# One step of a hybrid diffusion backbone: the adaLN modulation gathered by selection matmuls instead of transposes

## The chip, the cores and the metric

The kernel runs on one core of a Trainium2 chip. The metric is the device time of one execution in microseconds (us); lower is better.

## The reference, cut to what matters

Two streams of 128 tokens with 1024 features (context and latent tokens) go through two layers, and each sub-layer is modulated by vectors computed from a conditioning vector. Those vectors are what the change is about:

```python
def _modulation(cvec, ada_w, ada_b):
    m = jax.nn.silu(cvec) @ ada_w + ada_b          # (1, 1024) @ (1024, 6144)
    return jnp.split(m[:, None, :], 6, axis=-1)

for l in range(DEPTH):                             # DEPTH = 2
    sh1p, sc1p, g1p, sh2p, sc2p, g2p = _modulation(c_ctx[None, :], ada_w[l], ada_b[l])
    sh1s, sc1s, g1s, sh2s, sc2s, g2s = _modulation(c, ada_w[l], ada_b[l])
    hp = _rmsnorm(xp, norm1_w[l]) * (1 + sc1p) + sh1p
    hs = _rmsnorm(xs, norm1_w[l]) * (1 + sc1s) + sh1s
    ...                                            # mixer: layer 0 a gated recurrence (HGRN2), layer 1 attention
    xp = xp + g1p * op
    ...                                            # norm2, mixture of 64 experts, gate 2
```

Everything is fp32. There are 2 layers x 6 vectors = 12 parts, each for two conditioning vectors (c_ctx and c).

## The kernel before, in words

Activations are kept transposed: feature 8p + k of a stream is on partition p in chunk k. `mod[:, l, j, k, s]` holds part (l, j) in the same layout, for the streams s = 0, 1. `cond_act` holds silu(cond) with 32 columns per chunk k, two of them used and the others zero, so that it can be the 32-column weights of a matmul that fills one of four column groups of TensorE's array.

The weights of ada, of the recurrence's input projection (`in`) and of the attention's (`qkv`) come through five rooms of 2 MB in SBUF (`stage`). SyncE (SP) issues load n + 5 when the matmuls of load n are done. An ada part is two loads (halves). Before, a half is half of the input features for all 1024 outputs of its part: four chunks k, and for each of them four matmuls of 256 output columns, one in each column group, into PSUM bank 7 (columns 0 to 255). The two halves accumulate. Then `modulation` on VectorE (DVE) transposes bank 7 in 32x32 blocks into `mod_rows`, adds `ada_b`, writes `mod`, and for j = 1 and 4 makes the gain of a norm from it.

The order of the work is written out by hand in `ROUNDS`. Parts 0 and 1 (four halves) are made at the start, ahead of the first norm. Then there are 13 rounds; a round is (projection block b, recurrence items `middle`, items `end`, number of ada halves). Rounds 0 to 9 have a block b of kind f_fw, f_bw, q, v, gate (twice, for the head groups 0 and 1). On TensorE (PE) a round is: first half of the projection, the middle items, second half, the first ada half, the end items, the second ada half. Rounds 0 and 1 have one half each, rounds 2 to 9 two, rounds 10 and 11 one, round 12 none; rounds 10 to 12 have no block. Items are the steps of the recurrence of a head group: DECAY (none on PE), 0 to 2 (score levels), 3 (masked scores times values, keys turned), 4 (sums of squares, first state), 5 (keys of the other direction turned), 6 (second state), 7. On DVE a round is: middle items, `modulation` of the part that was finished in the round before, end items, the projection's own work; on ScalarE (ACT): middle and end items, then the projection's activation. An item 0 to 3 runs DVE (differences), ACT (exponentials), DVE (products), PE (scores). After round 12 come the output projection (`project_out`), the experts of layer 0, attention, and the experts of layer 1.

`copy` (L507) is an ACT activation Copy; `mm` (L1229) issues every matmul, so nearly all of PE has line L1229. The constants come as one table in two loads: the first columns (to `C_MASKF`) early on ACT's queue, the rest on SP's behind the first five stage loads; PE waits for the latter (`s_table`) ahead of round 0. In front of the first norm `h`, PE waits chunk by chunk.

Of the kernel before, what the change touches and what calls it, by code (L numbers as in the profile page):

```python
# [26 lines left out]
P = 128  # L27
D = 1024
K = D // P
T = 128  # L30
NT = 2 * T
# [15 lines left out]
C_ID, C_MASKF, C_MASKB, C_BEFORE, C_IOTA, C_WIN, C_WNEG, C_FLIP, C_END = np.cumsum(  # L47
    [0, 128, 128, 32, 128, 4 * SLOTS, 128, 128, 128]).tolist()


def shape_constants():
# [7 lines left out]
    c[:, C_IOTA:C_IOTA + 4 * SLOTS] = np.arange(4 * SLOTS)[None, :]  # L59
    start = np.clip(np.arange(GRID_W) - WIN_C // 2, 0, GRID_W - WIN_C)  # L60
# [8 lines left out]
def build(nc, io):  # L69
    ctx = ExitStack()  # L70
    with ctx:
# [106 lines left out]
        mod_rows = sc(2 * K * 32, (2, K, 32))  # L178
# [27 lines left out]
        before = consts[:, C_BEFORE:C_BEFORE + P]  # L206
        window = consts[:, C_WIN:C_WIN + P]
# [15 lines left out]
        ada_ps, mod_turned, mod_done = sem("ada_in_psum"), sem("mod_turned"), sem("mod_done")  # L223
# [82 lines left out]
        def stage_source(what):  # L306
            if what[0] == "ada":
                _, l, j, half = what
                src = io["ada_w"][l, :, j * D:(j + 1) * D].rearrange("(p k) n -> p k n", p=P)
                return src[:, half * K // 2:(half + 1) * K // 2]  # L310
# [10 lines left out]

        def stage_room(n):

            room = stage[rooms[n]]
            if stages[n][0] == "ada":
                return room.rearrange("p k n -> p (k n)").rearrange("p (k n) -> p k n", n=D)
            return room
# [33 lines left out]
        def _(sp):  # L361
# [5 lines left out]
            def load_stage(n):  # L367

                sp.dma_start(stage_room(n), stage_source(stages[n])).then_inc(stage_in[rooms[n]], 16)  # L369
# [131 lines left out]
        def _(act):  # L501
# [31 lines left out]

            act.wait_ge(s_small, SMALL)
# [9 lines left out]
            norm_root(0)  # L544
            norm(0, mod[:, 0, 0])
# [78 lines left out]
            for b, middle, end, _, _ in ada_rounds():  # L624
                for g, item in middle + end:
                    recur(g, item)
                if b is not None:
                    project(b)

# [147 lines left out]
        def _(dve):  # L777
# [35 lines left out]
            def modulation(n):  # L813

                l, j = parts[n]
                dve.wait_ge(ada_ps, 2 * n + 2)
                if n >= 2:
                    dve.wait_ge(mod_done, n - 1)
                dve.transpose(mod_rows[:, n % 2],  # L819
                              psum[:, 7, 0:NT].rearrange("p (q k) -> p k q", k=K))\  # L820
                   .then_inc(mod_turned, 1)
                dve.wait_ge(mod_turned, n + 1)
                dve.tensor_tensor(mod[:, l, j], mod_rows[:, n % 2, :, 0:2],
# [889 lines left out]
```

## Time and profile before

| | |
|---|---|
| Time, median of 3 runs | 1610.09 us (1609.21 to 1611.94) |
| The profiled execution's own time | 1611.94 us |
| Its span | 1610.1 us |
| PE busy | 1539.9 us (96% of the span), 13231 matmuls |
| DVE, ACT busy | 474.3 us (29%), 444.6 us (28%) |
| Mean granted TensorE clock | 0.977 |
| DMA | 510.53 MB, mean 317 GB/s |

The span runs from the first to the last instruction of one execution under the profiler; the time is that of the same execution as the device reports it. "Busy" is the time in which at least one instruction of the engine runs. In a row, PE is TensorE's matmul and PEld its weight load; a mean duration of a matmul holds its way through the array, so back-to-back matmuls are spaced closer than their mean. "Granted clock" is the clock that the chip's throttle allows TensorE, 1.00 for 2.4 GHz and 0.50 for 1.2 GHz.

### The profile page before, as it was taken

The numbers are of one execution on the slowest core, as the hardware profiler recorded it, in microseconds if no ns is written. First come the engines' busy times: TensorE is split into PE (matmuls) and PEld (weight loads), VectorE is DVE, ScalarE is ACT, GpSimd is POOL, SyncE is SP. The second block draws the span as 40 slices with busy tenths as digits, with TensorE's granted clock in tenths as the row PEclk, the third lists the DMA queues.
The fourth block names the chain that finished last, engine by engine and source line by source line (L and its number), as shares of the span: only waits on it lengthen the run. The fifth ranks groups of instructions, "written<-read, shape, count | busy, mean of one in ns | idle before, by whom it ended". The sixth has DMA issues, their size and how long they took to land.

```text
span 1610.1 us, 30773 instructions
## 1 busy us (share of the span) xinstructions
PE 1539.9 (96%) x13231; PEld 1108.2 (69%) x13231; DVE 474.3 (29%) x869; ACT 444.6 (28%) x1031; POOL 19.8 (1%) x25
## 2 busy tenths in 40 slices
PE   4999999899999999999998998899999999999996
PEld 3868768577667676767666858667676767676664
DVE  2144451612222222222223133522222222222224
ACT  3124231422222222222322022412223232223223
POOL 0000000200000000000000000200000000000000
PEclk8999999799999999999998999899999999999998
DMA  9987876469999999999995414539999999999970
GB/s 340 378 331 280 326 303 241 183 252 378 392 383 384 390 380 389 381 388 384 386 387 131 157 51 159 208 152 371 390 381 386 381 394 377 390 381 393 383 313 27
DMA packets 117826, 510.53 MB, mean 317 GB/s; under 512 B 11256, under 2 KB 19600, under 8 KB 85008
## 3 DMA queue, kind: packets, MB, share of 16 engines
q1 hardware_dynamic: 112544, 506.23, 80.8%
q10 hardware_dynamic: 5232, 3.57, 0.7%
q8 instruction: 39, 0.64, 0.2%
q14 instruction: 11, 0.09, 0.0%
HBM read 506.63 MB, written 3.15 MB: 317 GB/s over the span
## 4 chain that ended last, share of the span: by engine, by line
PE 92%; DVE 3%; ACT 2%; DMA 1%; SPq 1%; issue 0%; DVEq 0%; ACTq 0%
PE psum L1229 90%; DMA arena<-in_table 1%; PE psum L1538 1%; ACT arena L507 1%; SPq L369 1%; DVE arena L795 0%; DVE arena L843 0%; ACT arena L530 0%; ACT arena L736 0%; ACT L518 0%; PE psum L1685 0%; SPq L365 0%; DVE arena L797 0%; DVE arena L1122 0%; DVE arena L1118 0%
## 5 line engine op out<-in xcount | busy, mean ns | idle before, releaser
L1229 PE MATMUL psum<-arena 128*64 128x256 f32 (+8 forms) x12948 | 1509.3, 339 | 40.8 <-ACT arena L530 12.7
L1229 PEld LDWEIGHTS psum<-arena 128*64 128x64 f32 (+4 forms) x12948 | 1078.1, 136 | 465.3 <-issue 247.4
L507 ACT ACTIVATE arena<-psum 128x512 bf16<-128x512 f32 (+4 forms) x490 | 202.8, 431 | 452.7 <-PE psum L1229 341.8
L1118 DVE TENSOR_TENSOR arena<-psum,arena 128x512 f32<-128x512 f32 x128 | 88.0, 687 | 286.0 <-ACT arena L507 286.0
L507 ACT ACTIVATE arena<-arena 128x512 bf16<-128x512 f32 (+1 forms) x144 | 87.5, 617 | 111.4 <-DVE arena L1118 108.8
L1122 DVE TENSOR_TENSOR arena<-arena 128x512 bf16<-128x512 f32 x128 | 88.7, 693 | 98.0 <-ACT arena L507 98.0
L1109 DVE SCALAR_TENSOR_TENSOR arena<-arena,psum 128x256 f32<-128x256 f32 x64 | 30.7, 480 | 278.6 <-ACT arena L669 278.6
L669 ACT ACTIVATE arena<-psum 128x256 f32<-128x256 f32 x64 | 24.6, 384 | 299.2 <-PE psum L1229 299.2
L1103 DVE COPY arena<-psum 128x512 f32<-128x512 f32 x64 | 44.2, 691 | 137.3 <-PE psum L1229 137.3
L843 DVE SCALAR_TENSOR_TENSOR arena<-psum,arena 128x128 f32<-128x128 f32 x64 | 17.9, 343 | 62.7 <-PE psum L1229 62.7
L514 ACT ACTIVATE arena<-arena 128x512 f32<-128x512 f32 x20 | 12.3, 628 | 72.7 <-DVE arena L843 72.6
L496 POOL TENSOR_TENSOR arena<-arena 128x512 f32<-128x512 f32 (+1 forms) x16 | 18.1, 1167 | 1023.0 <-ACT arena L507 1023.0
L1538 PE MATMUL psum<-arena 128*128 128x128 f32 x128 | 24.9, 276 | 2.0 <-DVE arena L1109 2.0
L1030 DVE TENSOR_TENSOR arena<-arena 128x256 bf16<-128x256 f32 x64 | 26.6, 415 | 0.0
L819 DVE STREAM_TRANSPOSE arena<-psum 128x256 f32<-128x256 f32 x12 | 5.4, 446 | 69.8 <-issue 44.6
L555 ACT ACTIVATE arena<-psum 128x1024 f32<-128x1024 f32 x8 | 8.2, 1025 | 62.0 <-PE psum L1229 62.0
L507 ACT ACTIVATION_READ_ACCUMULATOR arena<-psum 64x1 f32 x128 | 25.1, 196 | 0.8
L530 ACT ACTIVATE arena<-arena 128x128 f32<-128x128 f32 x32 | 12.7, 480 | 17.4 <-DVEq L835 9.6
L1538 PEld LDWEIGHTS psum<-arena 128*128 128x128 f32 x128 | 13.0, 140 | 2.9 <-DVE arena L1109 2.9
L924 DVE TENSOR_TENSOR arena<-arena 128x1024 f32<-128x1024 f32 x12 | 14.1, 1218 | 0.1
L795 DVE RECIPROCAL arena<-arena 128x256 f32<-128x256 f32 x5 | 8.8, 1754 | 13.1 <-ACT arena L518 13.1
L797 DVE TENSOR_TENSOR arena<-arena 128x512 f32<-128x512 f32 (+1 forms) x15 | 12.2, 865 | 0.2
(138 smaller groups left out, 301.2 us busy)
## 6 DMA issues: line engine op xcount, KB each, us to landing
arena<-in_moe_w_gate SPq DMA_DIRECT2D x64, 2048.0 KB, 9.6
arena<-in_moe_w_up SPq DMA_DIRECT2D x64, 2048.0 KB, 14.2
arena<-in_moe_w_down SPq DMA_DIRECT2D x64, 2048.0 KB, 10.5
arena<-in_ada_w SPq DMA_DIRECT2D x24, 2048.0 KB, 13.2
arena<-in_hgrn_w_in SPq DMA_DIRECT2D x10, 2048.0 KB, 13.3
arena<-in_na_w_qkv SPq DMA_DIRECT2D x6, 2048.0 KB, 19.1
arena<-in_hgrn_w_out SPq DMA_DIRECT2D x1, 4096.0 KB, 14.2
arena<-in_na_w_o SPq DMA_DIRECT2D x1, 4096.0 KB, 12.7
```

Of the source, the lines that this page charges most:

```text
L369: sp.dma_start(stage_room(n), stage_source(stages[n])).then_inc(stage_in[rooms[n]], 16)
L496: pool.tensor_tensor(out, h_rest[:, a, ks], h_tok[:, part, a, ks], ALU.subtract)\
L507: return act.activation(out, in_, ACT.Copy, **kw)
L669: act.activation(silu[:, j], psum[:, 4, 0:F], ACT.Silu).then_inc(M.silu, 1)
L843: ins = dve.scalar_tensor_tensor(out=xT[:, k, at], in0=psum[:, k // 2, (k % 2) * NT + s * T:(k % 2) * NT + (s + 1) * T], scalar=g[:, k, s: ...
L1030: dve.tensor_tensor(onehot[:, j].rearrange("p a (e s) -> p a e s", e=2), slots.unsqueeze(1).unsqueeze(1).broadcast_to(shape), ranks.unsque ...
L1103: dve.tensor_copy(xg[:, j, 4:8], psum[:, 7, :].rearrange("p (k t) -> p k t", t=P)).then_inc(M.xg[1], 1)
L1109: dve.scalar_tensor_tensor(out=hid[:, j], in0=silu[:, j], scalar=slot_w[:, j:j + 1], in1=psum[:, 4, F:2 * F], op0=ALU.mult, op1=ALU.mult). ...
L1118: dve.tensor_tensor(y_rest[:, ds], psum[:, 6 + half, :], y[:, j, 0, ds], ALU.subtract)\
L1122: ins = dve.tensor_tensor(y[:, j, 2, ds], y_rest[:, ds], y[:, j, 1, ds], ALU.subtract)
L1229: return pe.matmul(out, lhsT, rhs, start=start, stop=stop, skip_group_check=True, **kw)
L1538: ins = pe.transpose(psum[:, 5, c * P:(c + 1) * P], hid[:, j, c * P:(c + 1) * P], ident)
```

## The change

An ada half is now 512 output columns of its part for all 1024 input features, loaded as eight rows of 512 floats (2 KB) a partition, as the other stages are, and `stage_room` goes. The eight chunks k are dealt to the four column groups (k = 4i + c), each with 512 columns, so that bank 7 holds four partial sums, each in two rows of its 32-row group. ACT copies the bank into `mrow` (`ada_rows`), each half into its own 512 columns. When both are there, PE runs eight matmuls with the 128x128 weights `mrow[:, k::8]` and the constant `sel` of two columns (ones at rows 32g + s), which add the four partial sums and turn the row into columns (`ada_columns`), into columns 0 to 15 of bank 7. DVE adds `ada_b` to them straight out of PSUM; its transpose goes. `ada_columns` of a part stands on PE behind the middle items of the round in which DVE had its `modulation`, and `ada_rows` on ACT behind the activation of the round's projection. The constant table grows by two columns, in the part that is loaded first.

```diff
--- before.py
+++ after.py
@@ -44,8 +44,8 @@
 BLOCK_W = K * BLOCK
 
 
-C_ID, C_MASKF, C_MASKB, C_BEFORE, C_IOTA, C_WIN, C_WNEG, C_FLIP, C_END = np.cumsum(
-    [0, 128, 128, 32, 128, 4 * SLOTS, 128, 128, 128]).tolist()
+C_ID, C_SEL, C_MASKF, C_MASKB, C_BEFORE, C_IOTA, C_WIN, C_WNEG, C_FLIP, C_END = np.cumsum(
+    [0, 128, 2, 128, 32, 128, 4 * SLOTS, 128, 128, 128]).tolist()
 
 
 def shape_constants():
@@ -57,6 +57,9 @@
     c[:, C_MASKB:C_MASKB + 32] = i % 32 >= np.arange(32)[None, :]
     c[:, C_BEFORE:C_BEFORE + P] = i < j
     c[:, C_IOTA:C_IOTA + 4 * SLOTS] = np.arange(4 * SLOTS)[None, :]
+    for g in range(4):
+        for s in range(2):
+            c[32 * g + s, C_SEL + s] = 1.0
     start = np.clip(np.arange(GRID_W) - WIN_C // 2, 0, GRID_W - WIN_C)
     col = np.arange(P) % GRID_W
     inside = (col[None, :] >= start[col][:, None]) & (col[None, :] < start[col][:, None] + WIN_C)
@@ -175,7 +178,7 @@
         AT = dif[1]
         fb_sb = sc(UNITS * 32, (UNITS, 32))
         scan_keep = sc(UNITS * T)
-        mod_rows = sc(2 * K * 32, (2, K, 32))
+        mrow = sc(D, (D,))
         x_tok = cut(2 * D, (2, D), at=scratch_at)
         lbrow = cut(3 * P, (3, P), at=scratch_at + 2 * D)
 
@@ -204,6 +207,7 @@
         mask_f = consts[:, C_MASKF:C_MASKF + P]
         mask_b = consts[:, C_MASKB:C_MASKB + 32]
         before = consts[:, C_BEFORE:C_BEFORE + P]
+        sel = consts[:, C_SEL:C_SEL + 2]
         window = consts[:, C_WIN:C_WIN + P]
         window_neg = consts[:, C_WNEG:C_WNEG + P]
         flip = consts[:, C_FLIP:C_FLIP + P]
@@ -220,7 +224,7 @@
         x_ps, x_sb = sem("xT_in_psum"), sem("xT_in_sbuf")
         lb_ps, lb_shift, lb_exp = sem("lb_in_psum"), sem("lb_shifted"), sem("lb_exp")
         cond_done = sem("cond_act_done")
-        ada_ps, mod_turned, mod_done = sem("ada_in_psum"), sem("mod_turned"), sem("mod_done")
+        ada_ps, ada_row, sel_ps, mod_done = sem("ada_in_psum"), sem("ada_rows"), sem("ada_cols_in_psum"), sem("mod_done")
         sq_done, ssum, root = sem("squares"), sem("square_sums"), sem("root")
         x_normed, gains = sem("x_normed"), sem("gains_ready")
         h_done = [sem("h_first_half"), sem("h_second_half")]
@@ -306,8 +310,7 @@
         def stage_source(what):
             if what[0] == "ada":
                 _, l, j, half = what
-                src = io["ada_w"][l, :, j * D:(j + 1) * D].rearrange("(p k) n -> p k n", p=P)
-                return src[:, half * K // 2:(half + 1) * K // 2]
+                src = io["ada_w"][l, :, j * D + half * BLOCK:j * D + (half + 1) * BLOCK]
             elif what[0] == "in":
                 c = COL[what[2]] + what[1] * BLOCK
                 src = io["hgrn_w_in"][0, :, c:c + BLOCK]
@@ -318,13 +321,6 @@
 
         rooms = [(n - stages0 + 3) % 5 for n in range(stages0)] + [3, 4, 0, 1, 2, 0]
         room_count = [rooms[:n + 1].count(rooms[n]) for n in range(len(rooms))]
-
-        def stage_room(n):
-
-            room = stage[rooms[n]]
-            if stages[n][0] == "ada":
-                return room.rearrange("p k n -> p (k n)").rearrange("p (k n) -> p k n", n=D)
-            return room
 
         def block_used(n):
 
@@ -366,7 +362,7 @@
 
             def load_stage(n):
 
-                sp.dma_start(stage_room(n), stage_source(stages[n])).then_inc(stage_in[rooms[n]], 16)
+                sp.dma_start(stage[rooms[n]], stage_source(stages[n])).then_inc(stage_in[rooms[n]], 16)
 
             def load_gate_up(m, j, expert):
                 for w, name in enumerate(("moe_w_gate", "moe_w_up")):
@@ -531,6 +527,13 @@
                                                  bias=shift[:, k, s:s + 1])
                     ins.then_inc(h_done[0], 1)
 
+            def ada_rows(n):
+
+                act.wait_ge(ada_ps, n + 1)
+                if n % 2 == 0 and n >= 2:
+                    act.wait_ge(sel_ps, n // 2)
+                copy(mrow[:, (n % 2) * BLOCK:(n % 2 + 1) * BLOCK], psum[:, 7, :]).then_inc(ada_row, 1)
+
             act.wait_ge(s_small, SMALL)
             act.wait_ge(ready, 5)
             act.activation(cond_act[:, :, 0:2], cond.rearrange("p s k -> p k s"), ACT.Silu).then_inc(cond_done, 1)
@@ -542,6 +545,8 @@
             act.wait_ge(lb_shift, 1)
             act.activation(lb, lb, ACT.Exp).then_inc(lb_exp, 1)
             norm_root(0)
+            for n in range(4):
+                ada_rows(n)
             norm(0, mod[:, 0, 0])
 
             def project(b):
@@ -621,11 +626,13 @@
                 elif item == 7:
                     state_out(g, 1)
 
-            for b, middle, end, _, _ in ada_rounds():
+            for b, middle, end, _, adas in ada_rounds():
                 for g, item in middle + end:
                     recur(g, item)
                 if b is not None:
                     project(b)
+                for n in adas:
+                    ada_rows(n)
 
             def experts_front(m):
                 M = moe[m]
@@ -813,14 +820,8 @@
             def modulation(n):
 
                 l, j = parts[n]
-                dve.wait_ge(ada_ps, 2 * n + 2)
-                if n >= 2:
-                    dve.wait_ge(mod_done, n - 1)
-                dve.transpose(mod_rows[:, n % 2],
-                              psum[:, 7, 0:NT].rearrange("p (q k) -> p k q", k=K))\
-                   .then_inc(mod_turned, 1)
-                dve.wait_ge(mod_turned, n + 1)
-                dve.tensor_tensor(mod[:, l, j], mod_rows[:, n % 2, :, 0:2],
+                dve.wait_ge(sel_ps, n + 1)
+                dve.tensor_tensor(mod[:, l, j], psum[:, 7, 0:2 * K].rearrange("p (k s) -> p k s", s=2),
                                   ada_b[:, l, j].unsqueeze(2).broadcast_to((P, K, 2)), ALU.add).then_inc(mod_done, 1)
                 if j in (1, 4):
                     m = 2 * l + j // 4
@@ -1263,22 +1264,32 @@
                 n = at_stage[0]
                 at_stage[0] += 1
                 pe.wait_ge(stage_in[rooms[n]], 16 * room_count[n])
-                return stage_room(n)
+                return stage[rooms[n]]
 
             def ada(n):
 
                 w = staged()
-                part, half = n // 2, n % 2
-                if half == 0 and part:
-                    pe.wait_ge(mod_turned, part)
-                for i in range(K // 2):
+                if n % 2:
+                    pe.wait_ge(ada_row, n)
+                elif n:
+                    pe.wait_ge(mod_done, n // 2)
+                for i in range(K // 4):
                     for c in range(4):
-                        ins = mm(psum[32 * c:32 * c + 32, 7, 0:NT], cond_act[:, half * K // 2 + i, :],
-                                 w[:, i, c * NT:(c + 1) * NT], half == 0 and i == 0, half == 1 and i == K // 2 - 1)
+                        ins = mm(psum[32 * c:32 * c + 32, 7, :], cond_act[:, 4 * i + c, :], w[:, 4 * i + c, :],
+                                 i == 0, i == K // 4 - 1)
                 ins.then_inc(ada_ps, 1)
 
-            for n in range(4):
-                ada(n)
+            def ada_columns(n):
+
+                pe.wait_ge(ada_row, 2 * n + 2)
+                for k in range(K):
+                    ins = mm(psum[:, 7, 2 * k:2 * k + 2], mrow[:, k::K], sel, True, True)
+                ins.then_inc(sel_ps, 1)
+
+            for n in range(2):
+                ada(2 * n)
+                ada(2 * n + 1)
+                ada_columns(n)
             pe.wait_ge(s_table, 16)
 
 
@@ -1386,10 +1397,12 @@
                 elif item == 6:
                     state(g, 1)
 
-            for b, middle, end, _, adas in ada_rounds():
+            for b, middle, end, part, adas in ada_rounds():
                 def midway():
                     for g, item in middle:
                         recur(g, item)
+                    if part is not None:
+                        ada_columns(part)
 
                 if b is not None:
                     project(b, KINDS[b % 5] == "v", midway, norm=0 if b == 0 else None)
```

## Rows read from the trace of the kernel before

**Rows 1.** Chain that ended last, window 0:262; start us, us, what.
```profile
39.63 102.45 PE psum L1229 x820
...
163.66 62.72 PE psum L1229 x588
```

**Rows 2.** By window: PE, PEld, DVE, ACT, POOL busy (count), granted clock, DMA share, GB/s.
```profile
50.00:100.00 50.00, 50.00 (x306) 36.99 (x305) 14.39 (x22) 10.05 (x11) 0.00 (x0) 1.00 0.91 344
```

**Rows 3.** Waits, window 0:262: us in total, times, longest us.
```profile
SPq L369 <- PE psum L1229: 154.2, 25, 17.6
...
PEld psum L1229 <- DMA arena<-in_ada_w: 0.3, 1, 0.3
```

**Rows 4.** Timeline of the start; start us, us, engine, line, operation, count.
```profile
19.86 9.69 PE L1229 MATMUL psum<-arena 128*128 128x256 f32 x80 [1.50 <-ACT arena L514]
...
25.99 0.48 ACT L518 ACTIVATE arena<-psum,arena 128x256 f32<-128x256 f32 x1 [1.88 <-PE psum L1229]
...
31.29 3.71 PE L1229 MATMUL psum<-arena 128*32 128x256 f32 x64 [1.75 <-DVE arena L819]
...
36.07 3.19 ACT L530 ACTIVATE arena<-arena 128x128 f32<-128x128 f32 x8 [9.60 <-DVEq L835]
```

**Rows 5.** Groups by form, window 0:420: count | busy us, mean ns | idle before.
```profile
L1229 PE MATMUL psum<-arena 128*32 128x256 f32 x768 | 45.8, 381 | 2.4 <-DVE arena L819 2.4
...
L507 ACT ACTIVATE arena<-psum 128x512 f32<-128x512 f32 x22 | 13.0, 593 | 26.3 <-PE psum L1229 18.4 <-PE psum L1358 7.1 <-PE psum L1440 0.8
...
L1229 PE MATMUL psum<-arena 128*32 128x32 f32 x384 | 5.0, 197 | 0.0
```

**Rows 6.** Timeline of rounds 2 and 3: weight loads of projection, ada, projection.
```profile
74.11 13.68 PEld L1229 LDWEIGHTS psum<-arena 128*128 128x128 f32 x64 [0.41 <-issue]
...
88.12 3.18 PEld L1229 LDWEIGHTS psum<-arena 128*32 128x32 f32 x64 [0.33 <-issue]
...
91.72 0.30 PEld L1229 LDWEIGHTS psum<-arena 128*128 128x128 f32 x2 [0.41 <-issue]
```

**Rows 7.** Timeline of layer 0's router.
```profile
289.55 6.32 PE L1229 MATMUL psum<-arena 128*128 128x64 f32 x28
```

**Rows 8.** Busy time by window, within the router.
```profile
294.00:296.00 2.00, 2.00 (x11) 2.00 (x11) 0.00 (x0) 0.09 (x1) 0.00 (x0) 0.50 0.99 399
```

**Rows 9.** Busy time by window, where the granted clock falls and rises.
```profile
38.00:38.50 0.50, 0.00 (x0) 0.00 (x0) 0.26 (x2) 0.50 (x3) 0.00 (x0) 0.86 1.17 308
45.00:45.50 0.50, 0.50 (x4) 0.45 (x3) 0.00 (x0) 0.00 (x0) 0.00 (x0) 0.81 1.01 410
```

**Rows 10.** Timeline of the end of round 4 and of round 5.
```profile
130.39 0.63 ACT L577 ACTIVATE arena<-arena 128x512 f32<-128x512 f32 x1
...
131.34 10.55 PEld L1229 LDWEIGHTS psum<-arena 128*128 128x128 f32 x64 [0.41 <-issue]
...
135.58 1.71 DVE L968 TENSOR_TENSOR arena<-arena 32x256 f32<-32x256 f32 x4
```

**Rows 11.** Chain that ended last, the tail of the recurrence.
```profile
237.49 0.46 DVE arena L819
...
238.40 1.24 DVE arena L972
...
240.76 2.00 PE psum L1229 x4
...
242.79 1.12 ACT arena L614
...
248.15 13.98 PE psum L1229 x61
```

**Rows 12.** Timeline of the tail: ACT's table load ahead of Ln.
```profile
241.22 1.28 ACT L614 ACT_TABLE_LOAD   x1
```

**Rows 13.** Busy time by window: ada's loads, then the first projection's.
```profile
22.00:26.00 4.00, 4.00 (x16) 2.96 (x19) 0.88 (x5) 2.09 (x4) 0.00 (x0) 0.66 1.02 410
33.00:36.00 3.00, 2.00 (x39) 0.94 (x32) 0.81 (x3) 0.00 (x0) 0.00 (x0) 1.00 1.05 392
```

## The prediction

> **What bounds the kernel now.** I read the chain of waits over the first 262 us first, since all twelve modulation parts are made there. From 39.6 us on it is TensorE and nothing else for almost 200 us [rows 1]; the window shows PE busy 50.00 of 50.00 us with the DMA share at 0.91 [rows 2]. Then the waits: the weight stages are issued when TensorE frees a room (SP waits for PE 154.2 us), while TensorE waited for an ada load 0.3 us in all [rows 3]. So in these rounds a microsecond of PE work is a microsecond of time, and a load or VectorE work is free until it makes PE wait. Two places differ: the start, where PE waits for the table and h (to 39.63 us, where the first row of [rows 1] begins), and the tail of the recurrence (237.5 to 248.2 us), where a chain over four engines sets the end. The timelines of the start, of round 5 and of the tail show who is late there [rows 4, 10, 11].
>
> **The ada matmuls.** An fp32 matmul is two instructions: before, 768 of them with 256 columns take 45.8 us, 1.9 us a half [rows 5]; two halves back to back take 3.60 us (88.12 to 91.72) [rows 6], 1.8 us each. The new half has 16 instructions of 512 columns in place of 32 of 256. Is the price per column or per instruction? Instructions of 32 columns on the same 32-wide tiles cost 5.0 us for 384, 13 ns each, against 60 ns for 256 columns [rows 5]. So it is the columns, which stay the same: saving 0, bounds 0 to 0.2 us a half. The weight stages move the same bytes in rows of 2 KB in place of 4 KB. The first ada loads ran at 410 GB/s, the hgrn load behind them at 392 [rows 13]: 4%, some 0.8 us over the four ada stages before the table. The table then lands at 40.4 us; see the start.
>
> **The selection matmuls, the largest term.** Each part gets 8 fp32 matmuls with 128x128 weights and two moving columns, so 16 weight loads and 16 matmuls. No row shows two columns. The nearest is the router: 28 instructions with 128x128 fp32 weights and 64 columns in 6.32 us, 0.226 us each [rows 7], at granted clock 0.50 [rows 8], hence 0.113 us at full clock, though 64 columns of streaming need only half of that (256 columns take 14.0 us / 64 = 0.22 us by the project from 74.1 to 88.1 us [rows 6]). So the load of the weights sets this price, and fewer columns don't lower it: 16 x 0.113 = 1.8 us a part. Lower bounds: if the 62 columns left out come off, 0.113 - 0.053 = 0.06 us, 1.0 us a part; if everything of it hides, the 13 ns of the 32-column instructions, 0.2 us. Upper bound 16 x 0.226 = 3.6 us, if the clock is low. I take 1.8, since the router has weights, type and pattern in common.
>
> The Trainium skill (TensorE: Matmul & The Clock Gate, section Back-to-back issue gap) puts matmuls of 1 to 64 columns at a floor of about 25 ns from start to start; by that alone a part would cost an estimated 16 x 25 ns = 0.4 us and the whole change about +7 us. No row here shows that floor with full weights, and 0.226 us at the half clock speaks for the load.
>
> **Rounds.** Parts 2 to 9 are selected midway in a project, all on PE: 8 x 1.8 = 14.4 us. The copies bring three kinds of wait. (a) The second half may start only when ACT has copied the first out of bank 7: 0.59 us [rows 5] and 0.1 for semaphores. Where recurrence work stands between the halves it is hidden. In rounds 2 and 7 (only the decay there, no PE work) it isn't: 2 x 0.7 = 1.4 us. (b) ACT works in order, and the copy of the second half stands before the next round's exponentials, so ACT is held until PE has finished the round. It matters in round 5: from the end of the last ada half, ACT copies (0.65), loads the Exp table (1.28, the size of [rows 12]; before it was loaded while PE still worked) and starts item 3's exponentials. From the first of them (130.39) to the joined scores (135.58 + 1.71 = 137.29) it is 6.9 us [rows 10], so the scores are ready 8.8 us into the round, and PE wants them at its midpoint, 6.9 us in (131.34 to about 138.2, half of a project's 13.7 us of loads): 1.9 us of wait. Elsewhere either no table load follows the copy or less must be done by the midpoint; I reckon nothing. (c) VectorE's add now waits for the midpoint, and the end items' differences and products, and gate's product, are queued behind it. After the midpoint PE has 6.9 + 1.8 us before it needs them, the longest chain (item 2) some 8 us: nothing, but with under 1 us in hand. The transposes (0.46 us each [rows 11]) leave VectorE; it is not the bound, so they give nothing. Rounds: 14.4 + 1.4 + 1.9 = 17.7 us.
>
> **Tail.** Before, ada's last result of part 10 goes to the transpose at 237.49 and the copy of o starts at 238.40 [rows 11]. Now: ACT copy 0.65, selection 1.85, add and gain 0.5 (what is left of those 0.91 without the transpose), 3.0 us after 237.47: 2.1 us later. Then ACT has a 0.6 us copy more ahead of the Ln table load [rows 12], so Ln waits for the table and not for PE's sums (square, then 0.6 + 0.6 + 1.28 = 2.5 us, against the 2.0 to 242.79): 0.5 us. Last, part 11's selection goes between turning the keys and the state matmul at 248.15: its copy delays ACT by 0.3, the selection takes 1.8, and 0.67 of it fills PE's old wait: 1.5 us. Tail: 4.1 us.
>
> **Start.** Sums end at 25.95 (ACT's root starts 25.99) [rows 4]. Then ada 1.8, copy 0.7, ada 1.8, copy 0.7, selection 1.8, add 0.25: 33.0. Again 1.8 + 0.7 + 1.8 + 0.7 + 1.8: 39.85; add and gain 0.5, and the first pair of ACT's norm (8 take 3.19 us, so 0.8): h is ready at 41.2, after the table. PE starts 1.6 us later than 39.63. The clock: it fell near 38.4, 3.4 us after PE's last matmul at 35.0, and came back at 45.1 [rows 9]. Now PE's last dense work ends at 37.3 and project starts at 41.2, with only selections between; the router's 64-column instructions did not bring the clock up in over 5 us [rows 7, 8], so I count selections as idle. It falls again: no gain.
>
> **Sum.** 17.7 + 4.1 + 1.6 = 23.4 us. The profiled execution took 1611.94 us (span 1610.1) and would take 1635.3; it stood 1.85 us above the median of 1610.09, which gives 1633.5.
>
> **Rivals.**
> - Weights partly hidden, 1.0 us a part: 12 x 0.8 = 9.6 less, 1623.9; with 0.2 us a part, 19.2 less, 1614.3. For it: transfers and loads overlap in dense stretches. Against it: the router row.
> - The clock falls in the tail: after the last ada half PE has some 4.4 us with only transposes and a selection, where before it was about 2.4. The half clock then lasts some 5 to 6 us, as after 39.63, costing 2.6: 1636.1. It decides if two-column work counts as idle.
> - The clock falls between ada halves at the start (2.85 us of selection and waits from 30.25 on): ada halves and selections at half speed, +4: 1637.5.
> - The clock stays up at the start: 2.8 less by the 5.5 us at half clock [rows 9]: 1630.7.
> - The other side: ada's price is per instruction after all. Half the instructions make a half 0.9 us cheaper, 24 x 0.9 = 21.6 us, and 1611.9 is no difference. It decides where a half costs under 0.95 us. The 13 ns row speaks against it.
>
> **How the numbers follow.** Forecast as summed 0.50 (1630 to 1637), cheap selections 0.14, clock in the tail 0.20, clock low early 0.08, clock kept 0.05, ada per instruction 0.03. The range takes in 1.0 us selections below and both clock cases with a microsecond of further waits above: 1622 to 1640. 0.2% is 3.2 us, about what a measurement of this kernel can tell from no change. Slower by more 0.95, within 0.03, faster 0.02.
>
> **What would show it.** In the profile after: 192 matmuls of 128x2 at some 0.11 us spacing; ada halves of 16 instructions still 1.8 us long; 24 more ACT copies of 128x512; PE waiting for ACT between ada halves in rounds 2 and 7, and about 2 us before the values in round 5; project of round 0 starting near 41.2; experts' stages unchanged. I am wrong if the selections take under 1 us, if a half takes clearly less than 1.8 us, or if VectorE's later start makes PE wait in several rounds.

## The result: slower by 4.2%, and the profile after

The changed kernel takes 1678.32 us (median of 4 runs, 1677.00 to 1679.94) against 1609.65 us before (4 runs): a ratio of 1.0424, with a 95% interval of [1.0407, 1.0443]. The span of the profiled execution is 1676.7 us against 1610.1, 66.6 us more. The forecast was 1633.5 us with a range to 1640; the sign was right, the size was not: the change costs three times what was reckoned.

Three stretches are compared, from the chain of waits of the changed kernel (start us, us, what):

```profile
31.70 3.98 PE psum L1230 x16
36.02 3.61 PE psum L1230 x16
43.02 3.98 PE psum L1230 x16
48.55 55.27 PE psum L1230 x256
103.85 0.61 ACT arena L503
104.59 53.38 PE psum L1230 x420
...
166.85 3.84 PE psum L1230 x32
...
295.26 1.90 PE psum L1230 x16
297.18 0.61 ACT arena L503
297.83 3.98 PE psum L1230 x16
302.16 3.65 PE psum L1230 x16
...
312.82 7.59 PE psum L1230 x28
```

- Start: PE begins round 0 at 48.55 us, before at 39.63 [rows 1]: +8.9 (forecast 1.6).
- Rounds: from there to the end of part 10's last ada half 248.6 us (48.55 to 297.16), before 197.8 (39.63 to 237.47 [rows 1, 11]): +50.8 (forecast 17.7).
- Tail: from 297.16 to the second state matmul at 316.8 (312.82 plus the selection of 3.98) 19.6 us, before 10.7 (237.47 to 248.15 [rows 11]): +9.0 (forecast 4.1).
- All behind it: 66.6 - 8.9 - 50.8 - 9.0 = -2.1 us, in unchanged code.

Groups by form, 0 to 320 us, of the changed kernel (the counterpart of [rows 5]; the last line is from the page):

```profile
L1230 PE MATMUL psum<-arena 128*32 128x512 f32 x384 | 49.5, 635 | 4.0 <-ACT arena L503 3.2 <-DVE arena L824 0.7
L1230 PE MATMUL psum<-arena 128*128 128x2 f32 x192 | 46.8, 374 | 2.7 <-ACT arena L503 2.5 <-PE psum L1369 0.2
L503 ACT ACTIVATE arena<-psum 128x512 f32<-128x512 f32 x34 | 19.9, 595 | 67.2 <-PE psum L1230 65.1 <-PE psum L1369 1.6 <-ACT arena L503 0.5
L824 DVE TENSOR_TENSOR arena<-psum,arena 128x16 f32<-128x16 f32 x12 | 2.1, 175 | 144.4 <-PE psum L1230 144.4
```

The 192 selection instructions are there as counted, but they take 46.8 us: a burst of 16 at full clock takes 3.98 us, 0.248 us each, where 0.113 was reckoned. The ada matmuls are half as many for about the same time (49.5 us, some of it at half clock, against 45.8).

Busy time by window around the selection of round 2 (columns as in [rows 2]; the last line is the counterpart of the row there):

```profile
93.50:94.00 0.50, 0.50 (x4) 0.45 (x3) 0.50 (x3) 0.00 (x0) 0.00 (x0) 0.99 0.09 25
94.00:94.50 0.50, 0.50 (x3) 0.36 (x3) 0.50 (x3) 0.00 (x0) 0.00 (x0) 0.50 0.06 8
...
97.00:97.50 0.50, 0.50 (x3) 0.39 (x2) 0.50 (x2) 0.00 (x0) 0.00 (x0) 0.59 0.00 0
97.50:98.00 0.50, 0.50 (x4) 0.45 (x3) 0.50 (x2) 0.42 (x1) 0.00 (x0) 1.00 0.00 0
50.00:100.00 50.00, 50.00 (x230) 40.99 (x229) 6.60 (x13) 8.65 (x10) 0.00 (x0) 0.94 0.78 284
```

That is the second loss: the granted clock goes to 0.50 behind a part's selections, though PE is busy in every window, and is back 3.5 us later. PE's 50 us from 50 to 100 hold 230 matmuls, before 306. Read window by window, the clock is low in 11 stretches between 36 and 306 us, 55 us together (a twelfth follows at 316); before, between 36 us and the end of round 12, in one of 7 us [rows 9].

### The profile page after: what moved, and what is told of

The parts are those of the page before. It is cut to its first block, busy times and chain, and to the rows that moved or that the text cites. A ratio compares the mean times of both kernels' runs of the same rounds, so it can differ in the third digit from the quotient of the medians.

```text
span 1676.7 us, 30416 instructions
## 1 busy us (share of the span) xinstructions
PE 1604.1 (96%) x13039; PEld 1150.6 (69%) x13039; DVE 468.4 (28%) x857; ACT 458.7 (27%) x1055; POOL 18.6 (1%) x25
## 4 chain that ended last, share of the span: by engine, by line
PE 92%; DVE 4%; ACT 3%; DMA 1%; issue 1%; ACTq 0%; DVEq 0%
PE psum L1230 90%; ACT arena L503 1%; PE psum L1551 1%; DMA arena<-in_moe_router_bias 1%; DVE arena L802 0%; DVE arena L844 0%; ACT arena L526 0%; ACTq L500 0%; DVE arena L1064 0%; ACT arena L743 0%; ACT L514 0%; PE psum L1698 0%; DVE arena L804 0%; DVE arena L1123 0%; DVE arena L1119 0%
## 5 line engine op out<-in xcount | busy, mean ns | idle before, releaser
L1230 PE MATMUL psum<-arena 128*64 128x256 f32 (+9 forms) x12756 | 1573.9, 348 | 42.8 <-ACT arena L526 14.3
L1230 PEld LDWEIGHTS psum<-arena 128*64 128x64 f32 (+3 forms) x12756 | 1120.5, 141 | 488.9 <-issue 278.1
L503 ACT ACTIVATE arena<-psum 128x512 f32<-128x512 f32 (+4 forms) x514 | 217.2, 440 | 508.3 <-PE psum L1230 402.6
L824 DVE TENSOR_TENSOR arena<-psum,arena 128x16 f32<-128x16 f32 x12 | 2.1, 175 | 144.4 <-PE psum L1230 144.4
L844 DVE SCALAR_TENSOR_TENSOR arena<-psum,arena 128x128 f32<-128x128 f32 x64 | 17.7, 344 | 65.3 <-PE psum L1230 65.3
```

What stands on the lines that cost most here:

```text
L503: return act.activation(out, in_, ACT.Copy, **kw)
L844: ins = dve.scalar_tensor_tensor(out=xT[:, k, at], in0=psum[:, k // 2, (k % 2) * NT + s * T:(k % 2) * NT + (s + 1) * T], scalar=g[:, k, s: ...
L1230: return pe.matmul(out, lhsT, rhs, start=start, stop=stop, skip_group_check=True, **kw)
```

## The experiments

The yardstick below is round 2 of the recurrence, read as the weight loads (PEld) from the start of the projection to the start of the next ada half. Before, it is 88.12 - 74.11 = 14.01 us [rows 6]. What a kernel has beyond that is the price of one part's selection, with its effect on the clock. A burst is the 16 selection instructions of one part, one behind the other.

### The weights side by side

```diff
-        mrow = sc(D, (D,))
+        mrow = sc(D, (K, P))
@@ ada_rows
-                copy(mrow[:, (n % 2) * BLOCK:(n % 2 + 1) * BLOCK], psum[:, 7, :]).then_inc(ada_row, 1)
+                copy(mrow[:, :, (n % 2) * 64:(n % 2 + 1) * 64],
+                     psum[:, 7, :].rearrange("p (m k) -> p k m", k=K)).then_inc(ada_row, 1)
@@ ada_columns
-                    ins = mm(psum[:, 7, 2 * k:2 * k + 2], mrow[:, k::K], sel, True, True)
+                    ins = mm(psum[:, 7, 2 * k:2 * k + 2], mrow[:, k], sel, True, True)
```

> The changed kernel, but ACT writes mrow sorted by k, so that the 128 weight columns of each selection lie side by side in SBUF instead of eight words apart. Theory STRIDE (the price of 0.25 us an instruction is the load of weights read with a step of eight words): the 192 selection instructions come down to about 0.11 us each, 1.8 us a part in place of 4.0, which is 26 us of the 66.6 us of added span; the bursts get too short for the clock to fall in most rounds, up to 16 us more. Time 1632 to 1652. Theory NARROW (an fp32 matmul of two columns costs 0.25 us whatever its weights' layout, since load and matmul don't overlap): unchanged within 0.3%, 1678.

Measured: 1633.27 us, ratio 1.0143 [1.0126, 1.0160], within 0.3 us of the forecast of the whole change. The PE and ACT groups by form, 0 to 320 us:

```profile
L1230 PE MATMUL psum<-arena 128*128 128x2 f32 x192 | 22.9, 250 | 2.7 <-ACT arena L503 2.6
...
L503 ACT ACTIVATE arena<-psum 128x512 f32<-128x512 f32 x34 | 20.0, 600 | 56.1 <-PE psum L1230 54.0 <-PE psum L1369 1.6 <-ACT arena L503 0.5
```

Its timeline, at the end of the start and over round 2:

```profile
38.27 1.95 PE L1230 MATMUL psum<-arena 128*128 128x2 f32 x16 [0.71 <-ACT arena L503]
42.38 2.93 PE L1230 MATMUL psum<-arena 128*128 128x256 f32 x6 [2.16 <-DMA arena<-in_table]
...
76.97 15.47 PEld L1230 LDWEIGHTS psum<-arena 128*128 128x128 f32 x80 [0.84 <-issue]
92.76 0.16 PEld L1230 LDWEIGHTS psum<-arena 128*32 128x32 f32 x8 [0.33 <-issue]
```

And its windows of the rounds:

```profile
50.00:100.00 50.00, 49.18 (x258) 36.78 (x257) 8.53 (x13) 10.18 (x11) 0.00 (x0) 1.00 0.91 330
100.00:200.00 100.00, 98.03 (x747) 71.32 (x746) 30.88 (x43) 32.74 (x41) 0.00 (x0) 1.00 0.79 281
```

The same instructions on as many bytes take 0.119 us each; round 2 is 15.79 us, so a part costs 1.78. ACT's copy that sorts the columns costs what the plain one does (600 ns against 595). And the clock stays at 1.00 from 48.5 us to the end of the rounds. So one thing, that `mrow[:, k::K]` is read with a step of eight words, carries both losses: 1678.3 - 1633.3 = 45 us.

### A step of two and of four words

The same edit, but with the copy dealing the columns so that a weight's columns lie two or four words apart (`mrow[:, k // 2, :, k % 2]`, `mrow[:, k // 4, :, k % 4]`).

> The changed kernel with mrow laid out so that the weight columns of a selection lie two words apart, in place of eight (changed kernel) or one (contig). If any gap doubles the load: 0.25 us an instruction and 1678. If the price follows the distance (words touched per column), 0.12 to 0.15 us and 1633 to 1645.

> As step2, with the weight columns four words apart. One word gave 0.119 us an instruction (22.9 us for 192), two words 0.129 (a burst of 2.06 us), eight words 0.248 (3.96 us). If the load reads by lines of a fixed width and pays for each line touched, four words cost about half of eight: 0.13 to 0.15 us and 1635 to 1641. If the price jumps somewhere between two and eight words, 0.25 us and 1678.

Measured: 1638.3 us, ratio 1.0165 [1.0148, 1.0183], for two; 1672.33 us, 1.0386 [1.0368, 1.0403], for four. The start's first selection in the timelines of both kernels, four words first, and the beginning of round 0 with two:

```profile
30.17 3.90 PE L1230 MATMUL psum<-arena 128*128 128x2 f32 x16 [0.71 <-ACT arena L503]
```

```profile
31.24 2.06 PE L1230 MATMUL psum<-arena 128*128 128x2 f32 x16 [0.71 <-ACT arena L503]
...
46.57 9.73 PE L1230 MATMUL psum<-arena 128*128 128x256 f32 x32 [1.57 <-ACT arena L526]
```

By such bursts at full clock (1.95, 2.06, 3.90 and 3.96 us) the price per instruction is 0.122, 0.129, 0.244 and 0.248 us at one, two, four and eight words: two words are nearly free, and all of the loss comes between two and four. Four words also bring back the clock falls: 11 low stretches between 33 and 304 us, as many as with eight. With two words there is none between 52 and 266 us. Of its 5 us over the kernel with side-by-side weights, 4.2 are there when round 0 begins (46.57 against 42.38 us): its clock was low from 34.8 to 52.0 us, over two ada halves and a selection of the start, in the other only from 41.4 to 48.5. That such a fall among the start's ada halves is not a matter of the step alone shows in a kernel further below: with weights side by side and bursts of 1.95 us there, (c) has one from 32.4 to 39.3 us.

### The price taken out, one by one

(a) Only the first of the eight selections of a part (`for k in range(1)`): the modulation of features 8p + 1 to 8p + 7 is left out. (b) The selections stay strided, but from round 2 on each has 256 moving columns (254 of them surplus and never read). (c) The same with the weights side by side.

```diff
@@ ada_columns, (b)
-                    ins = mm(psum[:, 7, 2 * k:2 * k + 2], mrow[:, k::K], sel, True, True)
+                    ins = mm(psum[:, 7, 2 * k:2 * k + wide], mrow[:, k::K], consts[:, C_SEL:C_SEL + wide], True, True)
```

> The changed kernel with only the first of the eight selection matmuls of each part; the modulation is wrong except in chunk 0. Everything else of the change stays: 2 KB rows, 512-column halves, copies and waits. If selections and the clock behind them are nearly the whole loss: 12 x 0.5 us of selections, 3.3 us of waits in rounds 2, 5 and 7, some 3 us at the start and 2 in the tail, 1610 + 14 = 1624, range 1618 to 1630, and no fall of the clock in rounds 2 to 9. If the rest of the change carries much of the loss (slower loads, a later VectorE), over 1640.

> The changed kernel, but from round 2 on each selection matmul moves 256 columns (sel and what lies behind it in the table) in place of 2; the surplus columns are overwritten by the next chunk's or never read, so the result is that of the reference. Theory STRIDE with CLOCK: streaming 256 columns takes 0.21 us, less than the load's 0.25, so the spacing of the instructions stays at 0.25 us, while the array is now busy and the clock does not fall in rounds 2 to 9: 1658 to 1664. Theory NARROW, with load and matmul one after the other: 0.25 + 0.21 us an instruction, 10 parts x 16 x 0.21 = 34 us more, less the clock's 16: about 1696.

> Weights side by side as in contig, 256 columns moved as in wide (rounds 2 on; surplus columns overwritten or never read). If the spacing is the larger of load and stream, it is 0.213 to 0.22 us here in place of 0.12, so 10 parts x 16 x 0.095 = 15 us more than contig, 1648, range 1644 to 1652; the columns that were free behind the strided load are then not free. If load and stream add up, 0.33 us each and 1667.

Measured: (a) 1622.01 us, ratio 1.0075 [1.0058, 1.0092]; (b) 1658.21 us, 1.0293 [1.0273, 1.0312], 20 us less than the change itself with 128 times the columns; (c) 1648.42 us, 1.0241 [1.0224, 1.0258]. Round 2 of (b), its weight loads, and a window of its rounds:

```profile
83.54 17.51 PEld L1230 LDWEIGHTS psum<-arena 128*128 128x128 f32 x80 [0.84 <-issue]
101.39 0.16 PEld L1230 LDWEIGHTS psum<-arena 128*32 128x32 f32 x8 [0.33 <-issue]
```

```profile
100.00:200.00 100.00, 97.22 (x687) 70.32 (x686) 33.50 (x42) 32.20 (x40) 0.00 (x0) 1.00 0.71 255
```

The same two rows of round 2 in (c), and then in the changed kernel:

```profile
76.19 17.13 PEld L1230 LDWEIGHTS psum<-arena 128*128 128x128 f32 x80 [0.84 <-issue]
93.65 0.16 PEld L1230 LDWEIGHTS psum<-arena 128*32 128x32 f32 x8 [0.33 <-issue]
```

```profile
82.46 19.06 PEld L1230 LDWEIGHTS psum<-arena 128*128 128x128 f32 x80 [0.84 <-issue]
101.85 0.16 PEld L1230 LDWEIGHTS psum<-arena 128*32 128x32 f32 x8 [0.33 <-issue]
```

| round 2, weights and moving columns | us | beyond 14.01 | clock in the round |
|---|---|---|---|
| step 8, 2 columns (the change) | 19.39 | 5.38 | falls |
| step 8, 256 columns (b) | 17.85 | 3.84 (0.240 each) | 1.00 |
| step 1, 256 columns (c) | 17.46 | 3.45 (0.216 each) | 1.00 |
| step 1, 2 columns | 15.79 | 1.78 (0.111 each) | 1.00 |
| step 8, 2 columns, one selection of eight (a: 75.73 to 90.11) | 14.38 | 0.37 | 1.00 |

The table separates the two losses. 256 columns behind a strided load cost nothing more (3.84 us against the 3.96 of a burst with two): the load alone sets the spacing, and the larger of load and stream counts, not their sum. With 256 columns, and the load as slow as before, the clock doesn't fall in the rounds: the strided read by itself does not lower it. The falls came behind bursts of strided loads with two columns. The rounds of (b) take 232.3 us (49.57 to 281.87) against 248.6, so the clock falls cost some 16 us. And (a) shows what the change costs with seven of eight selections gone: 12 us over before.

### The selections between the projection's matmuls

In rounds 2 to 9 the eight selections no longer stand together at the midpoint, but one by one between the matmuls of the projection's first half, strided, and in a second kernel with the weights side by side.

```diff
@@ project
+                            if a == 0 and k and part is not None:
+                                ada_columns(part, (k - 1, k) if k == K - 1 else (k - 1,))
```

> The changed kernel with its strided weights, but in rounds 2 to 9 the eight selections of a part stand one by one between the matmuls of the projection's first half. Theory CLOCK (a burst of 4 us of selections makes the granted clock fall for 3.4 or 6.9 us behind it, 42 us in rounds 2 to 9, which costs half of that): no fall in these rounds, 16 to 20 us less; selections cost as much as before or up to 1.5 us a part less where a load hides behind a projection matmul of 0.21 us: 1648 to 1662. If the falls have another cause (the copies, the waits for them), the clock falls as before and the time stays at 1678.

> Weights side by side as in contig, and selections one by one between the matmuls of the projection's first half as in spread (rounds 2 to 9). Theory: the first load of each selection hides behind a projection matmul of 0.21 us, the second does not; spread took about 1.1 us a part off the strided burst that way, and PE no longer waits 1.8 us in round 5, since VectorE's add is no longer held to the midpoint. So 1633 less 8 x 0.8 and less 1.8: 1625, range 1621 to 1630. Rival: a load of 0.11 us needs no cover and nothing is gained by spreading: 1631 to 1634.

Measured: strided 1650.16 us, ratio 1.0248 [1.0231, 1.0265]; side by side 1632.52 us, 1.0130 [1.0113, 1.0147]. Round 2's weight loads, strided:

```profile
81.92 16.67 PEld L1230 LDWEIGHTS psum<-arena 128*128 128x128 f32 x80 [0.84 <-issue]
98.92 0.16 PEld L1230 LDWEIGHTS psum<-arena 128*32 128x32 f32 x8 [0.33 <-issue]
```

Strided, it wins back 28 us of the change's 69: round 2 takes 17.0 us (81.92 to 98.92), 3.0 for the selection, and from 52.5 us to the end of the rounds nothing runs at the low clock. That part of each load now hides behind a stream of 256 columns is the likely reason. Side by side there is nothing more to win (15.80 us in round 2 against 15.79): the two kernels' intervals overlap. There the early selection doesn't help round 5 either: PE still starts the values at 149.89 us, when ACT's chain behind the Exp table is done.

The last burst of each kernel stands whole in the tail, and in both the clock was low under it. Strided, with a window, and then side by side, with a window:

```profile
287.12 3.96 PE L1230 MATMUL psum<-arena 128*128 128x2 f32 x16 [0.40 <-ACT arena L503]
...
288.00:291.00 3.00, 3.00 (x14) 3.00 (x14) 0.10 (x1) 0.00 (x0) 0.00 (x0) 0.50 1.00 417
```

```profile
270.29 3.50 PE L1230 MATMUL psum<-arena 128*128 128x2 f32 x16 [0.41 <-ACT arena L503]
...
270.50:273.50 3.00, 3.00 (x16) 3.00 (x16) 0.77 (x1) 0.22 (x1) 0.00 (x0) 0.50 0.97 406
```

Side by side, the burst takes 3.50 us at half clock against 1.95 at full: its price goes with TensorE's clock. Strided, it takes 3.96 us either way: that price does not, though the clock was at 0.50 over three quarters of it. So whatever sets the price of the step, it does not go with the granted clock.

### The same read elsewhere, and the clock at the start

The kernel before has weights with a step of eight, too. In fp32 the output projection reads `late[:, h, k::K]`, with 256 moving columns. Two windows of the kernel before, the first within that projection, the second within the attention's input projection, whose weights lie side by side, with as many moving columns:

```profile
255.00:275.00 20.00, 20.00 (x85) 20.00 (x85) 2.25 (x8) 1.26 (x2) 0.00 (x0) 1.00 0.80 287
874.00:894.00 20.00, 20.00 (x95) 17.60 (x94) 0.00 (x0) 1.02 (x1) 0.00 (x0) 1.00 0.00 1
```

That is about 0.24 us an instruction against 0.21 to 0.22, as in (b) and (c). No kernel sorted these weights; by the difference of 0.02 us, the 128 instructions of each of the two output projections would give back an estimated 5 us in all. The experts' combine reads `y[:, j, part, k::K]`, in bf16. Two kernels sort `y` by k in the kernel before, all else as it was. The first keeps the order in which the operations walk (tokens' features as they lie in PSUM), and so writes with gaps of 128 elements; the second walks by k, and so writes runs of 64 and reads PSUM with the step. Here the first of the four writers, in both, and the combine:

```diff
@@ first kernel
-                    copy(y[:, j, 0, ds], psum[:, 6 + half, :]).then_inc(M.y_high, 1)
+                    copy(y[:, j, 0].rearrange("p (k m) -> p m k", k=K)[:, 64 * half:64 * (half + 1)],
+                         psum[:, 6 + half, :].rearrange("p (m k) -> p m k", k=K)).then_inc(M.y_high, 1)
@@ second kernel
-                    copy(y[:, j, 0, ds], psum[:, 6 + half, :]).then_inc(M.y_high, 1)
+                    copy(y[:, j, 0].rearrange("p (k m) -> p k m", k=K)[:, :, 64 * half:64 * (half + 1)],
+                         psum[:, 6 + half, :].rearrange("p (m k) -> p k m", k=K)).then_inc(M.y_high, 1)
@@ both
-                        ins = mm(psum[:, k // 2, (k % 2) * NT:(k % 2 + 1) * NT], y[:, j, part, k::K],
+                        ins = mm(psum[:, k // 2, (k % 2) * NT:(k % 2 + 1) * NT], y[:, j, part, k * P:(k + 1) * P],
```

> The kernel before, with the experts' outputs y (bf16) written sorted by k, so that the weights of the combine matmuls (24 a pair of experts, 256 columns moved) lie side by side in place of eight elements apart. In the trace of before 144 of them take 16.8 us, 0.117 us each, against 0.107 for streaming. If the strided load of bf16 weights is what they exceed it by: 3072 instructions x 0.01 = up to 30 us less, likelier 0.005 each and 15 us, 1595. If the excess is not the load's: 1610 as before. If ACT and VectorE get slower by writing with gaps: up to 10 us more.

> The kernel before, with the experts' bf16 y sorted by k on the reading side: each operation walks its operands as (k, m), so that it writes runs of 64 neighbours and reads PSUM with a step of eight words, as the fp32 copy of the modulation did at 0.60 us. If the earlier sorted y was dear because of gaps in what is written, ACT's and VectorE's operations come back to about 0.6 and 0.7 us and the time to that of before. If bf16 itself makes any rearranged copy dear, they stay at 2.3 us and the time near 1990 us. What the combine gains from weights that lie side by side is seen then: if a bf16 load of step eight costs twice one of step one, the combine's 256-column matmuls (in the kernel before 32 loads in 3.17 us, 0.099 each) come closer to each other and the time falls by some tens of us; if their stream of 256 columns already sets the spacing, as that 0.099 suggests, nothing changes (within 0.2%).

Measured for the first: 1994.02 us, ratio 1.2377 [1.2356, 1.2398]. Groups by form, 250 to 1610 us:

```profile
L514 ACT ACTIVATE arena<-psum 128x512 bf16<-128x512 f32 x104 | 256.2, 2463 | 50.6 <-PE psum L1236 50.6
L514 ACT ACTIVATE arena<-arena 128x512 bf16<-128x512 f32 x104 | 243.1, 2344 | 107.3 <-DVE arena L1125 107.3
L1129 DVE TENSOR_TENSOR arena<-arena 128x512 bf16<-128x512 f32 x95 | 232.1, 2443 | 249.1 <-ACT arena L514 249.1
```

For the second: 1610.18 us (11 runs) against 1610.43, ratio 0.9998 [0.9989, 1.0007]. Its groups, 340 to 1580 us:

```profile
L1236 PEld LDWEIGHTS psum<-arena 128*128 128x128 bf16 x4740 | 334.5, 97 | 50.4 <-issue 23.7 <-DVE arena L1129 4.5 <-ACT arena L514 1.4
...
L514 ACT ACTIVATE arena<-psum 128x512 bf16<-128x512 f32 x130 | 76.5, 588 | 63.6 <-PE psum L1236 63.6
```

The first kernel's loss is in what is written with gaps: the same conversion, with the gaps moved to the side that is read, is back from 2.46 us to 0.59. (Whether an fp32 write with such gaps is as dear wasn't tried: the modulation's copy walks by k as well.) And the combine gains nothing. Its loads got shorter, 97 ns in the mean against 112 in the same group before, but 32 of them still take 3.17 us, 0.099 each, in both kernels: a shorter load is hidden there, most likely behind the stream of 256 bf16 columns; that this stream sets the spacing is argued and wasn't tested.

The last edit keeps PE streaming at the start: in the kernel before, ten matmuls of 256 columns whose result is not used stand between the ada halves and the wait for the table; once by itself, once with the second sorted `y`.

```diff
             for n in range(4):
                 ada(n)
+            for n in range(10):
+                mm(psum[:, 6, 0:NT], ones, xT[:, 0], True, True)
             pe.wait_ge(s_table, 16)
```

> The kernel before, with ten matmuls of 256 columns (ones times a chunk of xT, result never read) between the last ada half of the start and the wait for the table, where PE stood still from 35.0 to 39.6 us. Theory CLOCK as in the prediction: the granted clock doesn't fall at 38.4, projection 0 runs at full speed and ends 2.8 us earlier: 1607, at least 2 us under before. If the fall costs nothing there (the start is bound by loads): 1610.

> The same with the ten 256-column matmuls at the start that keep the clock up there, the best version that the experiments point to. Theory: 1.6 to 2 us less than the other, some 1608.5 us or less. Rival: the start's 2 us don't show in the time (1610).

Measured by itself: 1608.84 us (10 runs) against 1610.49, ratio 0.9991 [0.9982, 1.0001]; with the sorted `y`: 1609.76 us (11 runs) against 1610.43, 0.9997 [0.9988, 1.0006]. Neither is told apart from before. In the first one's trace the granted clock stays up where it fell before [rows 9]:

```profile
39.00:44.00 5.00, 4.84 (x22) 4.29 (x23) 0.00 (x0) 1.02 (x1) 0.00 (x0) 1.00 1.04 342
```

Its rounds take 195.7 us in place of 197.8: the fall at the start cost about 2 us, near the 2.8 that the prediction put on it, a size that the times can't tell. No kernel tried is measurably faster than the one before; of the versions of the change the two with weights side by side are the best, 1.3 and 1.4% slower.

## Why the prediction was wrong, step by step

**The price of a selection: the step that failed.** It was 16 x 0.113 us, taken from the router "since the router has weights, type and pattern in common". Type and size were common, the pattern was not: the router's weights lie side by side. With columns side by side the row's figure holds nearly (0.119 us, and 0.219 at half clock against the row's 0.226), at eight words it is 0.248 at either clock, so 3.98 us a part, above what the prediction's upper bound of 3.6 allowed even for the half clock. This took 8 x (3.98 - 1.8) = 17.4 us in the rounds, and some 4.3 us each in start and tail. The trace of before held the right row, and I passed it over: the start's transposes of x have weights `x_tok[:, n % 2, k::K]`, 16 instructions in 3.65 us, 0.228 each, at granted clock 1.00. The timeline and a window of before:

```profile
6.71 3.65 PE L1236 MATMUL psum<-arena 128*128 128x128 f32 x16 [6.71 <-DMA arena<-in_x_sample]
```

```profile
7.00:8.00 1.00, 1.00 (x6) 1.00 (x5) 0.00 (x0) 0.35 (x1) 0.00 (x0) 1.00 0.79 254
```

16 x 0.228 would have given 3.65 us a part, 22 us more over the twelve. The loads of the router were indeed what set its price. The Trainium skill's rule for loads (TensorE: Matmul & The Clock Gate, section LDWEIGHTS (loading the stationary operand): a load costs its columns divided by 1.2 in ns, an estimated 107 ns for 128) is near the 0.119 us side by side and far from the 0.248 measured at eight words; the measurement decides. The floor of about 25 ns in the Trainium skill (TensorE: Matmul & The Clock Gate, section Back-to-back issue gap), weighed and set aside in the prediction, was not come near by the selections of any run: the least was 0.111 us.

**The clock in the rounds: not thought of.** "I count selections as idle" was applied to start and tail alone. What a burst does in the midst of the rounds' dense work was not asked. It lowered the clock every time: in the changed kernel a low stretch begins in, or within about 1 us behind, each of the twelve bursts. Of the rounds' +50.8 us, 31.8 are the eight bursts (8 x 3.98), 1.4 and 1.8 the waits below, and the 15.8 left are the clock, which the kernel with 256 columns confirms with 16.3. But the miss hangs on the first one: with bursts of 1.95 us no fall came in the rounds, and the forecast's silence would have been right.

**Ada halves per column: right.** A half of 16 instructions takes 1.9 us, as one of 32 did (1.96 in the chain, with its end, against the start's 1.9); the rival that halved it was off.

**Copy waits: right.** Between the ada halves of rounds 2 and 7 the chain has ACT's copy (103.85 above), and PE stands idle for 0.8 us each time (0.7 reckoned); in the other rounds it doesn't. VectorE's add, queued behind PE for 144.4 us in all, made PE wait 0.36 us ahead of an ada half in the start and as much in the tail (0.25 was reckoned for it in the start), and nowhere in the rounds.

**Round 5: right.** Timeline of the changed kernel:

```profile
157.99 0.60 ACT L503 ACTIVATE arena<-psum 128x512 f32<-128x512 f32 x1 [2.41 <-PE psum L1230]
158.60 1.28 ACT L582 ACT_TABLE_LOAD   x1
...
165.08 1.71 DVE L969 TENSOR_TENSOR arena<-arena 32x256 f32<-32x256 f32 x4
166.85 3.84 PE L1230 MATMUL psum<-arena 128*128 128x128 f32 x32 [1.82 <-DVE arena L969]
```

Copy, table, exponentials, scores at 166.8, 8.9 us behind the ada half's end (8.8 reckoned), and PE waits 1.82 (1.9).

**Tail: right but for the selections.** In the kernel with cheap ones it is 14.7 us against 10.7, +4.0 to the forecast 4.1. In the change the two bursts add 4.3, and the last ada half, now 3.65 us at half clock, covers the rest. The rival that the clock falls in the tail came true: low from 302.2 us, behind part 10's selection, and again from 315.9.

**Start: two sizes off.** With cheap selections PE starts at 42.38, +2.75 and not +1.6: h was ready as reckoned, but the table landed at 42.3 and not at 40.4, so PE waited 2.16 us for it. Why it came later than the 4% of the rows of 2 KB is open; no run changed the rows alone. In the change h came at 48.5: 4.3 us from the bursts, 1.65 because the third half ran at half clock (3.61 against 1.96), and 1.3 from halves, copies and sums that each ended a little later than reckoned. That was the rival "clock falls between ada halves", given 0.08. It doesn't need the dear burst: with bursts of about 2 us in the start it came in two kernels (two words; side by side with 256 columns in the rounds) and not in two others (side by side, together or spread).

In sum: with the cheap loads that were assumed, start, rounds and tail give +2.75, +18.2 (42.38 to 258.44) and +4.05 against 1.6, 17.7 and 4.1, with 4.2 us given back behind the recurrence, where nothing was reckoned. Read from the second state matmul to the end, the clock is low for 56 us in the trace of before, 53 in the changed kernel's and 47 in this one's; half of the differences, an estimated 2 and 5 us, is about the size of the 2.1 and 4.2 given back, in code that none of them changed. So that this kernel came within 0.3 us of the forecast is in part luck.

## What to carry to other kernels

Before pricing a matmul by a row, compare how its weights lie in SBUF, not only their shape and type: here an fp32 load with its columns four or eight words apart cost twice one with them side by side. Behind 256 fp32 columns it cost a tenth more (0.240 against 0.216 us), and in bf16, behind 256 columns, nothing that the time shows. Let the operation that writes the tile do the sorting and put the step on the side that it reads, where it cost nothing here. And ask of each group of small matmuls in a dense stretch what the granted clock does behind it: here PE was busy when the clock fell, and ran at half clock for 3.5 us and more behind one group after the other.

## What the runs showed that was not expected

- The price of a step is no slope: 0.122, 0.129, 0.244, 0.248 us at one, two, four, eight words.
- The strided burst costs the same at half clock (3.96 us), where the side-by-side one goes from 1.95 to 3.50.
- Adding work made the kernel faster: 254 surplus columns in each selection from round 2 on gave back 20 us of 1678, since they hid behind the load and the clock stayed at 1.00.
- ACT converts 128x512 to bf16 in 0.59 us when it reads PSUM with a step of eight words, and in 2.46 us when it writes with gaps of 128 elements.
